# V's scratch laid out by head, partition and block, and part of the head loads and four small stores issued from GpSimd's queue

## The chip, the cores and the metric

The kernel runs on the 8 cores of one Trainium2 chip, the same program on each with its own data. The metric is the device time of the slowest core in microseconds. TensorE is called PE, VectorE DVE, ScalarE ACT, GpSimd POOL and SyncE SP. SP computes nothing; it issues DMAs. Before the change POOL issued none.

## The reference

One layer of a hybrid encoder over a prompt of 2048 rows and a sample of 64 rows with 256 cached rows. After a layer norm and one input projection the width is shared by a pooling mixer, forgetting attention in 6 heads of 64, and a Mamba-2 scan; then an output projection, a norm, a SwiGLU block and a last norm. The part around the change:

```python
def fox_attend(q, k, v, c_q, c_k, pos_q, pos_k):
    s = jnp.einsum('bqhd,bkhd->bhqk', q, k).astype(jnp.float32) * (HEAD_DIM ** -0.5)
    s = s + jnp.swapaxes(c_q, 1, 2)[..., :, None] - jnp.swapaxes(c_k, 1, 2)[..., None, :]
    s = jnp.where(pos_k[None, :] <= pos_q[:, None], s, -jnp.inf)
    p = jax.nn.softmax(s, axis=-1)
    return jnp.einsum('bhqk,bkhd->bqhd', p.astype(v.dtype), v)
...
new_state = (k, v, logf, pool_new, conv_new, h_last)   # pool_new: last 15 inputs of the pooling; conv_new: last 3 of the convolution
```

## The kernel before, in words

Each core owns 256 prompt rows (a slab) as queries and computes keys and values of all rows up to them, slab by slab (the first 360 us). It parks them in scratch in HBM: keys by channel (`k_hi_ch`, `k_lo_ch`, a number split into a high and a low part), values by row (`v_rows`, row by head by channel), written from two staging tiles `vst` (L593) by turns. Then comes the attention (about 369 to 512 us), head by head, and then the output projection and the feed-forward part, whose 37 weight pieces are streamed.

Two sets of tiles, head h in set h % 2, hold what a head needs: `kB` (high keys and four rows for the bias, by `head_keys`, L515), `qC`, `qA`, `qB` (queries), `kA` (the main key tile, high keys over low keys) and `vS` (values with ones beside them), all by `head_load` (L533). SP issues all of that in the order of its program; a wait of one DMA holds all behind it. `head_keys(h)` for h of 2 and more waits for `s_mm`, the semaphore of the scores, until head h-2 has used its keys; the values wait for `pv`. POOL clears the pads of both sets first (L719 to L733), signalled by `sets_clear`, later does one small power for each scan chunk (L739), and little else.

Between head 1 and head 2 SP stores four small tensors, the tails: `out_conv`, `out_sconv` (896 pieces of 12 bytes each) and `out_pool`, `out_spool` (256 pieces of 60 bytes each), L650 to L654, on semaphore `ends_out`.

PE's loop over 54 units n (9 to a head) does `scores(n)` (L915, L916) and `values(n - 3)` (L934). From a head's fourth unit on it also does `chunk(h + 1, m)` (L850), the scores from which the next head's row maxima come. `chunk(h, 0)` waits for all of head h's `kB` and query loads, `scores` of a head's first unit for its `kA` and maxima, `values` of a head's first unit for `vS` and for ACT having copied the last head's sums out (`copy_values`, L1323). That copy of head 0 waits for all four tails: the tile into which DVE then writes the head's output lies where the tails are read from:

```python
act.wait_ge(pv, (h + 1) * HU)
act.wait_ge(*((o_done, h) if h else (ends_out, 64)))
a.activation(o_both[:, :], bank(o_bank(h))[:, 0:MIX], ACT.Copy).then_inc(o_copied, 1)
```

Of the kernel before, what the change touches and what calls it, by code (L numbers as in the profile page):

```python
# [18 lines left out]
F32 = mybir.dt.float32  # L19
# [116 lines left out]
GROUP = {g: n for n, g in enumerate(GROUPS)}  # L136
RING = 3
# [31 lines left out]
HU = len(HEAD_UNITS)  # L169
# [49 lines left out]
def build(nc, t):  # L219

    k_hi_ch, k_lo_ch = (nc.dram_tensor(n, [FOX_W, KCOLS], F32).ap() for n in ("k_hi_ch", "k_lo_ch"))
    v_rows = nc.dram_tensor("v_rows", [KCOLS, FH, HD], F32).ap()
    c_hi_rows, c_lo_rows = (nc.dram_tensor(n, [KB * FH, P], F32).ap() for n in ("c_hi_rows", "c_lo_rows"))
    v = nc.vector
    ctx = ExitStack()
# [210 lines left out]
    def rows(tile):  # L436
        return DEC if tile == SAMPLE_T else P
# [47 lines left out]

    HI = {g: n for n, g in enumerate(g for g in GROUPS if g[1] in ("k", "q", "ck"))}

    def v_stored(tile):

        return 16 * sum(2 if j >= 14 else 1 for j in range(tile % 2, tile + 1, 2))  # L490
# [37 lines left out]
            row = raw_view(kBt[i])[HD + 2 + r:HD + 3 + r, :].rearrange("o (i t) -> o i t", t=P)  # L528
            sp.dma_start(row, scr.rearrange("(i h) t -> h i t", h=FH)[h:h + 1]).then_inc(b_in[i], 16)

    def head_load(sp, h):

        i, own = h % 2, slice(h * HD, (h + 1) * HD)  # L533
        if h == 0:
            sp.wait_ge(evac[GROUP[OWN, "q", 2] % RING], GROUP[OWN, "q", 2] // RING + 1)
        if h < 2:
            sp.wait_ge(sets_clear, 2 * h + 2)
        part, b = slice((h % 2) * HD, (h % 2) * HD + HD), h // 2
        for dst, src in ((qC[i][0:HD, 0:MIX], qst_hi), (qA[i][0:HD, :], qst_hi), (qA[i][HD:P, :], qst_hi)):
            sp.dma_start(raw_view(dst), raw_view(src)[part, b, :]).then_inc(q_in[i], 16)  # L540
        sp.dma_start(raw_view(qB[i])[0:HD, :], qst_lo[part, b, :]).then_inc(q_in[i], 16)
        for dst, scr in ((kA[i][0:HD], k_hi_ch), (kA[i][HD:P], k_lo_ch)):
            sp.dma_start(raw_view(dst)[:, 0:KUSED], scr[own, 0:KUSED]).then_inc(k_in[i], 16)
# [15 lines left out]
    def _(sp):  # L559
# [27 lines left out]
        for s in range(SLABS):  # L587
            for kind, i in slab_groups(s):
                g = GROUP[s, kind, i]
                if kind == "v":  # L590
                    sp.wait_ge(evac[g % RING], g // RING + 1)
                    row0, r = (KB - 1) * P if i == SAMPLE_T else i * P, rows(i)
                    sp.dma_start(v_rows[row0:row0 + r].rearrange("t h c -> t (h c)"), vst[i % 2][0:r, :]).then_inc(v_out[i % 2], 16)  # L593
                    if s == OWN:
                        j = i - 14
                        sp.dma_start(t["out_v"][j * P:j * P + r], vst[i % 2][0:r, :]).then_inc(v_out[i % 2], 16)
                elif kind == "k" and i == 2:
                    sp.wait_ge(evac[g % RING], g // RING + 1)
                    w = slice(s * SLAB, (s + 1) * SLAB)
                    if s == OWN:  # L600
                        for src, scr in ((raw_view(kst_hi[:, :, :]), k_hi_ch), (kst_lo[:, :, :], k_lo_ch)):
                            sp.dma_start(k_view(scr, w), src[:, :, 0:SLAB]).then_inc(k_out, 16)
                            sp.dma_start(k_view(scr, slice(SEQ + PAST, KUSED)), src[:, :, SLAB:MIX]).then_inc(k_out, 16)
                    else:
                        for src, scr in ((raw_view(kst_hi[:, :, :]), k_hi_ch), (kst_lo[:, :, :], k_lo_ch)):
                            sp.dma_start(k_view(scr, w), src[:, :, 0:SLAB]).then_inc(k_out, 16)
                    if s in CACHE_V:
                        j = CACHE_V[s]
                        sp.dma_start(v_rows[SEQ + j * P:SEQ + (j + 1) * P].rearrange("t h c -> t (h c)"),
                                     t["cache_v"][j * P:(j + 1) * P]).then_inc(cv_out, 16)  # L610
# [38 lines left out]
        sp.wait_ge(conv_done, OWN + 1)
        sp.dma_start(t["out_conv"], xr[:, :, HALO + SLAB - CHIST:HALO + SLAB]).then_inc(ends_out, 16)  # L650
        sp.dma_start(t["out_sconv"], xrs[:, :, DEC:DEC + CHIST]).then_inc(ends_out, 16)
        sp.wait_ge(evac[GROUP[OWN, "u", 1] % RING], GROUP[OWN, "u", 1] // RING + 1)
        sp.dma_start(t["out_pool"], uT[:, :, HALO + SLAB - PHIST:HALO + SLAB]).then_inc(ends_out, 16)
        sp.dma_start(t["out_spool"], uTs[:, :, DEC:DEC + PHIST]).then_inc(ends_out, 16)  # L654
# [46 lines left out]
    def _(pool):  # L701
# [725 lines left out]
    def _(dve):  # L1427
# [594 lines left out]
```

## Time and profile before

| | |
|---|---|
| median of 2 runs | 768.84 us (766.73 to 770.95) |
| the profiled execution | 766.63 us; its slowest core spans 764.8 us (the eight: 756.9 to 764.8) |
| PE busy | 701.6 us, 92% |
| DVE, ACT, POOL busy | 469.5 (61%), 265.5 (35%), 30.7 us (4%) |
| DMA | 93.04 MB in 58777 packets, 23792 of them under 512 B |
| PE 120 to 180 us | busy 59.95 of 60 us |
| PE 400 to 440 us | busy 29.09 of 40 us, granted clock 0.79 |
| PE 440 to 500 us | busy 57.79 of 60 us, clock 1.00 |

PE is nearly full but for the first 20 us, the stretch from 380 to 430 us, two norms and the end. An idle bottleneck engine is what a shorter kernel can be had from, so the reading starts at the 400 to 440 us row.

### The profile page before, as it was taken

To read this page: it belongs to the slowest core of one execution; us is meant where nothing else is said; L and a number is where in the kernel's file an instruction comes from. 1 tells how busy PE (TensorE), PEld (TensorE's weight loads), DVE (VectorE), ACT (ScalarE), POOL (GpSimd) and SP (SyncE) were. 2 spreads that over 40 slices of the span, in tenths; PEclk is the share of its full clock that TensorE was granted. 3 is DMA by queue.
4 is the path that set the end of the run, shared out by engine and by line. 5 is a ranking of instruction groups with operands and counts; after the bars stand their busy time and mean duration, and the time that the engine had idled before them with its cause. 6 is when DMAs were issued, how large, how long until landed. Compare 5 with 4: busy or idle time off the path is not lost.

```text
span 764.8 us, 12382 instructions; the slowest of 8 cores (756.9 to 764.8 us)
## 1 busy us (share of the span) xinstructions
PE 701.6 (92%) x5116; PEld 676.0 (88%) x5116; DVE 469.5 (61%) x900; ACT 265.5 (35%) x416; POOL 30.7 (4%) x51
## 2 busy tenths in 40 slices
PE   1889999999999999999985899999699999999992
PEld 1779999999999999998864787889599999999992
DVE  5669475758475872465663677686655665564435
ACT  2254242424241424234331233535534334333310
POOL 0000000000000000010200000000000000000003
PEclk9989999999999999999987799999789999999996
DMA  9851222221223112325779567774136455545401
GB/s 227 226 139 70 66 73 66 73 67 63 66 67 105 52 37 78 97 66 163 149 151 77 100 117 146 167 275 162 59 121 258 173 171 192 189 166 176 155 1 58
DMA packets 58777, 93.04 MB, mean 122 GB/s; under 512 B 23792, under 2 KB 48504, under 8 KB 52800
## 3 DMA queue, kind: packets, MB, share of 16 engines
q1 hardware_dynamic: 56768, 85.16, 39.9%
q10 hardware_dynamic: 1952, 7.08, 3.0%
q8 instruction: 41, 0.67, 0.3%
q14 instruction: 16, 0.13, 0.1%
HBM read 77.10 MB, written 13.55 MB: 119 GB/s over the span
## 4 chain that ended last, share of the span: by engine, by line
PE 80%; SPq 7%; DVE 5%; DMA 4%; ACT 2%; issue 2%; POOL 0%; ACTq 0%; DVEq 0%; POOLq 0%
PE psum L769 21%; PE psum L770 21%; PE psum L771 21%; PE psum L934 5%; DMA kB<-c_lo_rows 2%; SPq L510 2%; PE psum L764 2%; PE psum L915 1%; PE psum L850 1%; PE psum L916 1%; SPq L578 1%; PE psum L814 1%; PE psum L833 1%; DMA wv_raw<-in_w_tok 1%; PE psum L825 1%
## 5 line engine op out<-in xcount | busy, mean ns | idle before, releaser
L1817 DVE TENSOR_TENSOR s_lo<-s_raw,s_hi 128x2048 fp32r<-128x2048 f32 x37 | 84.8, 2292 | 73.7 <-ACT s_hi L1364 73.5
L1364 ACT ACTIVATE s_hi<-s_raw 128x2048 fp32r<-128x2048 f32 x35 | 67.0, 1914 | 113.4 <-PE psum L771 113.4
L769 PE MATMUL psum<-h_hi,s_hi 128*128 128x264 f32 x352 | 101.5, 288 | 1.9 <-DVE h_lo L1896 1.9
L770 PE MATMUL psum<-h_lo,s_hi 128*128 128x264 f32 x352 | 101.3, 288 | 0.0
L771 PE MATMUL psum<-h_hi,s_lo 128*128 128x264 f32 x352 | 100.9, 287 | 0.0
L769 PE MATMUL psum<-hT_hi,wx_hi 128*128 128x256 f32 (+1 forms) x320 | 94.7, 296 | 3.1 <-DVE hT_lo L1475 2.6
L770 PE MATMUL psum<-hT_lo,wx_hi 128*128 128x256 f32 (+1 forms) x320 | 92.7, 290 | 0.0
L771 PE MATMUL psum<-hT_hi,wx_lo 128*128 128x256 f32 (+1 forms) x320 | 92.7, 290 | 0.0
L769 PE MATMUL psum<-hT_hi,wk_hi 128*128 128x256 f32 (+2 forms) x248 | 74.2, 299 | 0.5 <-DVE wk_lo L1470 0.5
L771 PE MATMUL psum<-hT_hi,wk_lo 128*128 128x256 f32 (+2 forms) x248 | 72.5, 292 | 0.0
L770 PE MATMUL psum<-hT_lo,wk_hi 128*128 128x256 f32 (+2 forms) x248 | 72.4, 292 | 0.0
L769 PEld LDWEIGHTS psum<-h_hi,s_hi 128*128 128x128 f32 x352 | 67.9, 193 | 2.0 <-issue 2.0
L771 PEld LDWEIGHTS psum<-h_hi,s_lo 128*128 128x128 f32 x352 | 67.5, 192 | 0.0
L770 PEld LDWEIGHTS psum<-h_lo,s_hi 128*128 128x128 f32 x352 | 67.4, 192 | 0.0
L769 PEld LDWEIGHTS psum<-hT_hi,wx_hi 128*128 128x128 f32 x320 | 62.0, 194 | 4.0 <-DVE hT_lo L1475 2.9
L770 PEld LDWEIGHTS psum<-hT_lo,wx_hi 128*128 128x128 f32 x320 | 62.1, 194 | 0.0
L771 PEld LDWEIGHTS psum<-hT_hi,wx_lo 128*128 128x128 f32 x320 | 62.0, 194 | 0.0
L934 PE MATMUL psum<-p_exp,v 128*128 128x256 f32 (+2 forms) x228 | 56.0, 374 | 5.6 <-issue 5.6
L769 PE MATMUL psum<-wv_hi,hT_hi 128*128 128x396 f32 (+3 forms) x160 | 56.7, 355 | 3.7 <-DVE wv_lo L1470 3.7
L770 PE MATMUL psum<-wv_lo,hT_hi 128*128 128x396 f32 (+3 forms) x160 | 55.9, 349 | 0.0
L771 PE MATMUL psum<-wv_hi,hT_lo 128*128 128x396 f32 (+3 forms) x160 | 55.7, 348 | 0.0
L1593 DVE TENSOR_REDUCE mx<-psum 128x1 f32<-128x512 f32 (+1 forms) x54 | 34.9, 659 | 30.9 <-PE psum L838 20.5
(266 smaller groups left out, 1555.7 us busy)
## 6 DMA issues: line engine op xcount, KB each, us to landing
s_raw<-in_w_stream SPq DMA_DIRECT2D x37, 1024.0 KB, 4.9
xb<-in_x_win ACTq DMA_DIRECT2D x13, 512.0 KB, 3.9
w_raw<-in_w_ch SPq DMA_DIRECT2D x10, 512.0 KB, 4.1
kB<-k_hi_ch SPq DMA_DIRECT2D x6, 592.0 KB
kA<-k_hi_ch SPq DMA_DIRECT2D x6, 592.0 KB, 6.7
kA<-k_lo_ch SPq DMA_DIRECT2D x6, 592.0 KB, 8.9
v<-v_rows SPq DMA_DIRECT2D x6, 576.0 KB, 10.9
v_rows<-v_stage SPq DMA_DIRECT2D x16, 192.0 KB, 1.9
```

The costliest lines, as they stand in the source:

```text
L510: sp.dma_start(unit_raw(n), src).then_inc(first_in[FIRST_UNIT[n]] if n < PREFIX_UNITS else w_in[n % 2], 16)
L578: sp.dma_start(dst[:], src).then_inc(consts_in, 16)
L764: mm = pe.transpose(rows_bank(tile)[:, b // 4, (b % 4) * P:(b % 4) * P + r], xb[0:r, tile % 3, b * P:(b + 1) * P], ident[0:r, 0:r])
L769: pe.matmul(out, lhs[0], rhs[0], start=first, stop=False)
L770: pe.matmul(out, lhs[0], rhs[1], start=False, stop=False)
L771: return pe.matmul(out, lhs[1], rhs[0], start=False, stop=last)
L814: mm = pe.transpose(dst, cv[:, b, j * P:(j + 1) * P], ident)
L825: mm = pe.matmul(out[:, 384 + at:390 + at], lhs, dta[:, j, :], start=(m == 0), stop=(m == len(parts) - 1))
L934: mm = pe.matmul(bank(o_bank(h))[:, q0:q0 + w], vS[i][:, kb, :], p_exp[:, n % NP_RING, a:a + w], start=first, stop=last)
L1364: a.activation(s_hi[u % HR][:, :, :], s_raw[u % RR][:, :, :], ACT.Copy).then_inc(s_hi_done, 1)
L1593: v.tensor_reduce(mx[:, j, c:c + 1], bank(A_BANK[n % 2])[:, 0:w], AX.X, ALU.max).then_inc(a_red, 1)
L1817: v.tensor_tensor(s_lo[u % HR][:, :, :], s_raw[u % RR][:, :, :], raw_view(s_hi[u % HR][:, :, :]), ALU.subtract).then_inc(s_lo_done, 1)
```

## The change

- The scratch for V becomes `v_heads`, head by partition by block by channel. A V tile is stored in 6 x 128 pieces of 256 bytes, where it was 128 rows of 1536 bytes. A head's values are then one run of 4608 bytes for each partition in HBM, where they were 18 pieces of 256 bytes; in SBUF they still go to 18 places of 256 bytes. The cached values, copied from HBM to HBM, were a contiguous block and are now 768 pieces each too.
- `head_load` is cut in two. `head_queries` (four query DMAs and the two of `kA`) is issued by POOL: for heads 0 and 1 after the clearing of each set, for 2, 3, 4 ahead of the power of scan chunks 0, 1, 2, for 5 after the last of these. The values stay on SP.
- The four tails are issued by POOL, behind head 1's queries and keys and ahead of head 2's.

```diff
-    v_rows = nc.dram_tensor("v_rows", [KCOLS, FH, HD], F32).ap()
+    v_heads = nc.dram_tensor("v_heads", [FH, P, KB, HD], F32).ap()
...
+    def head_queries(pool, h):
+        i, own = h % 2, slice(h * HD, (h + 1) * HD)
         if h == 0:
-            sp.wait_ge(evac[GROUP[OWN, "q", 2] % RING], GROUP[OWN, "q", 2] // RING + 1)
+            pool.wait_ge(k_out, 16 * (2 * SLABS + 2))
+            pool.wait_ge(ckv_out, 16 * 4)
+            pool.wait_ge(evac[GROUP[OWN, "q", 2] % RING], GROUP[OWN, "q", 2] // RING + 1)
+        if h < 2:
+            pool.wait_ge(sets_clear, 2 * h + 2)
+        else:
+            pool.wait_ge(s_mm, (h - 1) * HU)
+        part, b = slice((h % 2) * HD, (h % 2) * HD + HD), h // 2
+        for dst, src in ((qC[i][0:HD, 0:MIX], qst_hi), (qA[i][0:HD, :], qst_hi), (qA[i][HD:P, :], qst_hi)):
+            pool.dma_start(raw_view(dst), raw_view(src)[part, b, :]).then_inc(q_in[i], 16)
+        pool.dma_start(raw_view(qB[i])[0:HD, :], qst_lo[part, b, :]).then_inc(q_in[i], 16)
+        for dst, scr in ((kA[i][0:HD], k_hi_ch), (kA[i][HD:P], k_lo_ch)):
+            pool.dma_start(raw_view(dst)[:, 0:KUSED], scr[own, 0:KUSED]).then_inc(k_in[i], 16)
...
-        sp.dma_start(vS[i][:, 0:KB - 1, 0:HD], v_rows[0:(KB - 1) * P, h].rearrange("(i p) c -> p i c", p=P)).then_inc(v_in[i], 16)
-        sp.dma_start(vS[i][0:DEC, KB - 1, 0:HD], v_rows[(KB - 1) * P:KUSED, h]).then_inc(v_in[i], 16)
+        sp.dma_start(vS[i][:, 0:KB - 1, 0:HD], v_heads[h, :, 0:KB - 1]).then_inc(v_in[i], 16)
+        sp.dma_start(vS[i][0:DEC, KB - 1, 0:HD], v_heads[h, 0:DEC, KB - 1]).then_inc(v_in[i], 16)
...
-                    sp.dma_start(v_rows[row0:row0 + r].rearrange("t h c -> t (h c)"), vst[i % 2][0:r, :]).then_inc(v_out[i % 2], 16)
+                    sp.dma_start(v_block(KB - 1 if i == SAMPLE_T else i, r), by_head(vst[i % 2][0:r, :])).then_inc(v_out[i % 2], 16)
...
+            head_queries(pool, i)
+        pool.wait_ge(conv_done, OWN + 1)
+        pool.dma_start(t["out_conv"], xr[:, :, HALO + SLAB - CHIST:HALO + SLAB]).then_inc(ends_out, 16)
+        pool.dma_start(t["out_sconv"], xrs[:, :, DEC:DEC + CHIST]).then_inc(ends_out, 16)
+        pool.wait_ge(evac[GROUP[OWN, "u", 1] % RING], GROUP[OWN, "u", 1] // RING + 1)
+        pool.dma_start(t["out_pool"], uT[:, :, HALO + SLAB - PHIST:HALO + SLAB]).then_inc(ends_out, 16)
+        pool.dma_start(t["out_spool"], uTs[:, :, DEC:DEC + PHIST]).then_inc(ends_out, 16)
...
         for c, (r, _, _, _) in enumerate(CHUNK):
+            head_queries(pool, c + 2)
             pool.wait_ge(ss_done, c + 1)
             g.tensor_tensor(rr[0:r, :], ssum[0:r, :], half[0:r, :], ALU.pow).then_inc(rr_done, 1)
+        head_queries(pool, FH - 1)
```

The order on the engines shows where these land. On SP, the piece from head 1's loads to the first of head 2's, before the change (line, kind, out and in with buffer numbers, shape):

```order
L526 DMA kB_111<-k_hi_ch 64x2368
L529 DMA kB_111<-c_hi_rows 1x19x128
L529 DMA kB_111<-c_lo_rows 1x19x128
L540 DMA qC_115<-qst_hi 64x320
L540 DMA qA_113<-qst_hi 64x320 x2
L541 DMA qB_114<-qst_lo 64x320
L543 DMA kA_110<-k_hi_ch 64x2368
L543 DMA kA_110<-k_lo_ch 64x2368
L550 DMA v_112<-v_rows 128x18x64
L551 DMA v_112<-v_rows 64x64
L650 DMA out_conv<-xr 896x1x3
L651 DMA out_sconv<-xrs 896x1x3
```

The same piece of SP with the change:

```order
L534 DMA kB_111<-k_hi_ch 64x2368
L537 DMA kB_111<-c_hi_rows 1x19x128
L537 DMA kB_111<-c_lo_rows 1x19x128
L568 DMA v_112<-v_heads 128x18x64
L569 DMA v_112<-v_heads 64x64
L534 DMA kB_105<-k_hi_ch 64x2368
```

Ten DMAs between head 1's and head 2's `kB` are gone from it: four of queries, two of `kA` and four tails.

On POOL before the change, from the last clear of set 0 to the first power:

```order
L733 MEMSET v_106 64x64
L719 MEMSET qB_114 4x320
L719 MEMSET qC_115 4x384
L719 MEMSET qC_115 68x64
L719 MEMSET qC_115 2x384
L726 MEMSET kB_111 64x64
L727 MEMSET kB_111 4x2432
L729 MEMSET kA_110 128x64
L730 MEMSET v_112 128x19x64
L733 MEMSET v_112 64x64
L739 TENSOR_TENSOR rr<-ssum,half 128x2 x2
```

With the change, from the last clear of set 1 on (head 0's six DMAs stand in the same way behind the last clear of set 0):

```order
L744 MEMSET v_112 64x64
L552 DMA qC_115<-qst_hi 64x320
L552 DMA qA_113<-qst_hi 64x320 x2
L553 DMA qB_114<-qst_lo 64x320
L555 DMA kA_110<-k_hi_ch 64x2368
L555 DMA kA_110<-k_lo_ch 64x2368
L748 DMA out_conv<-xr 896x1x3
L749 DMA out_sconv<-xrs 896x1x3
L751 DMA out_pool<-uT 256x1x15
L752 DMA out_spool<-uTs 256x1x15
L552 DMA qC_109<-qst_hi 64x320
```

POOL's queue now holds six DMAs for each head, and the tails lie ahead of head 2's queries there, as they did on SP.

## Rows read from the trace of the kernel before

**Rows 1.** Windows: us, each engine busy (instructions), PE clock, DMA share, GB/s

```profile
388.00:392.00 4.00, 2.33 (x8) 2.04 (x9) 3.43 (x10) 0.54 (x1) 0.00 (x0) 0.51 0.83 179
392.00:396.00 4.00, 4.00 (x17) 3.37 (x16) 1.96 (x3) 0.66 (x2) 0.00 (x0) 0.63 1.06 190
...
404.00:416.00 12.00, 6.80 (x51) 6.35 (x49) 4.48 (x9) 2.23 (x5) 0.00 (x0) 0.83 1.01 34
...
420.00:424.00 4.00, 1.85 (x7) 1.68 (x8) 1.02 (x2) 0.06 (x1) 0.00 (x0) 0.50 0.96 204
```

**Rows 2.** Timeline of PE: start, length, instruction, [idle before <- releaser]

```profile
368.75 0.41 PE L850 MATMUL psum<-kB,qC 68*128 68x384 f32 x1 [0.45 <-issue]
...
389.67 0.66 PE L850 MATMUL psum<-kB,qC 68*128 68x384 f32 x1 [2.61 <-issue]
...
402.29 0.30 PE L915 MATMUL psum<-qA,kA 128*128 128x64 f32 x1 [0.52 <-ACT qB L1298]
...
410.52 0.28 PE L916 MATMUL psum<-qB,kB 68*128 68x256 f32 x1
416.38 1.51 PE L934 MATMUL psum<-p_exp,v 128*128 128x64 f32 x6 [5.58 <-issue]
422.15 0.66 PE L850 MATMUL psum<-kB,qC 68*128 68x384 f32 x1 [4.26 <-issue]
...
437.89 0.30 PE L915 MATMUL psum<-qA,kA 128*128 128x64 f32 x1 [0.52 <-ACT qB L1298]
...
460.24 0.30 PE L915 MATMUL psum<-qA,kA 128*128 128x64 f32 x1 [0.52 <-ACT qB L1298]
...
486.63 0.42 PE L850 MATMUL psum<-kB,qC 68*128 68x384 f32 x1
```

**Rows 3.** Timeline of ACT, the copy of head 0's sums

```profile
415.84 0.44 ACT L1327 ACTIVATE head_values_and_sums<-psum 128x320 f32<-128x320 f32 x1 [7.74 <-DMA out_spool<-uTs]
```

**Rows 4.** Timeline of SP's queue: start, time SP needs, DMA

```profile
366.55 0.58 SPq L541 DMA_DIRECT2D qB<-qst_lo  x1
...
385.46 0.58 SPq L541 DMA_DIRECT2D qB<-qst_lo  x1
...
388.84 6.89 SPq L551 DMA_DIRECT2D v<-v_rows  x1
395.77 0.64 SPq L650 DMA_DIRECT2D out_conv<-xr  x1
396.45 4.06 SPq L651 DMA_DIRECT2D out_sconv<-xrs  x1
...
401.77 1.48 SPq L654 DMA_DIRECT2D out_spool<-uTs  x1
403.30 0.76 SPq L526 DMA_DIRECT2D kB<-k_hi_ch  x1
...
407.24 0.58 SPq L541 DMA_DIRECT2D qB<-qst_lo  x1
...
479.32 0.45 SPq L526 DMA_DIRECT2D kB<-k_hi_ch  x1
```

**Rows 5.** Issue to landing, us: qB of heads 0 and 1, then of head 2

```profile
DMA to landing us min/median/max: 2.1/3.1/4.1
...
qB<-qst_lo SPq DMA_DIRECT2D x1, 80.0 KB, 14.8
```

**Rows 6.** Timeline of POOL: the last clear of set 0, and those of set 1

```profile
364.50 0.15 POOL L733 MEMSET v<- 64x64 f32 x1
...
379.71 2.12 POOL L727 MEMSET kB<- 4x2432 f32 x1
...
383.28 0.15 POOL L733 MEMSET v<- 64x64 f32 x1
```

**Rows 7.** DMA issues of V: queue, count, KB each, median us to landing

```profile
v<-v_rows SPq DMA_DIRECT2D x6, 576.0 KB, 10.9
v_rows<-v_stage SPq DMA_DIRECT2D x16, 192.0 KB, 1.9
```

More of the change, by code:

```diff
@@ L486, in build, with by_head, v_block @@
     HI = {g: n for n, g in enumerate(g for g in GROUPS if g[1] in ("k", "q", "ck"))}
+    def by_head(rows):
+        return rows.rearrange("p (h c) -> p h c", c=HD)
+    def v_block(kb, r):
+        return v_heads[:, 0:r, kb, :].rearrange("h p c -> p h c")
     def v_stored(tile):
@@ L529, in head_keys, with head_load @@
             sp.dma_start(row, scr.rearrange("(i h) t -> h i t", h=FH)[h:h + 1]).then_inc(b_in[i], 16)
-    def head_load(sp, h):
+    def head_queries(pool, h):
         i, own = h % 2, slice(h * HD, (h + 1) * HD)
         if h == 0:
-            sp.wait_ge(evac[GROUP[OWN, "q", 2] % RING], GROUP[OWN, "q", 2] // RING + 1)
+            pool.wait_ge(k_out, 16 * (2 * SLABS + 2))
[11 more added lines that the diff above has]
+            pool.dma_start(raw_view(dst)[:, 0:KUSED], scr[own, 0:KUSED]).then_inc(k_in[i], 16)
+    def head_load(sp, h):
+        i = h % 2
         if h < 2:
             sp.wait_ge(sets_clear, 2 * h + 2)
[L538 to L543, printed above, removed]
         if h == 0:
@@ L591, in _ @@
                     sp.wait_ge(evac[g % RING], g // RING + 1)
-                    row0, r = (KB - 1) * P if i == SAMPLE_T else i * P, rows(i)
-                    sp.dma_start(v_rows[row0:row0 + r].rearrange("t h c -> t (h c)"), vst[i % 2][0:r, :]).then_inc(v_out[i % 2], 16)
+                    r = rows(i)
+                    sp.dma_start(v_block(KB - 1 if i == SAMPLE_T else i, r), by_head(vst[i % 2][0:r, :])).then_inc(v_out[i % 2], 16)
                     if s == OWN:
@@ L608, in _ @@
                         j = CACHE_V[s]
-                        sp.dma_start(v_rows[SEQ + j * P:SEQ + (j + 1) * P].rearrange("t h c -> t (h c)"),
-                                     t["cache_v"][j * P:(j + 1) * P]).then_inc(cv_out, 16)
+                        sp.dma_start(v_block(SEQ // P + j, P), by_head(t["cache_v"][j * P:(j + 1) * P])).then_inc(cv_out, 16)
                 if (s, kind, i) == (5, "v", 10):
@@ L648, in _ @@
         head_load(sp, 1)
[L649 to L654, printed above, removed]
         for h in range(2, 5):
@@ L1495, in heads @@
             return ap.unsqueeze(2).broadcast_to([r, SH, HD])
-        def by_head(ap):
-            return ap.rearrange("p (h c) -> p h c", c=HD)
         def taps(out, src, b, w):
```

## The prediction

> **What bounds the kernel now.** Windows over the whole span come first: PE is full in every stretch but a few, and the widest hole in mid-kernel lies between 380 and 430 us. Windows of 4 us show that its price is not idle time alone: after PE has stood still its granted clock is 0.51 at 388 us and 0.63 at 392 us, and 0.50 at 420 us, where the full clock is 1.00 [rows 1]. The timeline of PE then names four stops [rows 2]. At 368.75 us `chunk(0, 0)` starts after an idle 0.45 us, at 389.67 `chunk(1, 0)` after 2.61, at 416.38 `values` of head 1 after 5.58 (the last matmul ahead of it began at 410.52), at 422.15 `chunk(2, 0)` after 4.26.
>
> What each waited for is read from ACT and SP. The stop of 5.58 us is the tails': ACT's copy of head 0's sums sat 7.74 us until `out_spool` had landed, and PE follows it by half a microsecond [rows 3]. The stop of 4.26 is the last query DMA of head 2: issued at 407.24, landed 14.8 us later, at 422.0 [rows 4, 5]. In the same queue it lay behind the tails, issued from 395.77 on. While they drain, from 404 to 416 us, DMA moves 34 GB/s with its engines counted as busy throughout [rows 1]. The stops at 368.75 and 389.67 are query DMAs as well: `qB` issued at 366.55 + 2.1 = 368.65, and at 385.46 + 4.1 = 389.6 [rows 4, 5].
>
> What the pair of stops at 416 and 422 costs in all is read from the first `scores` of heads 1, 2 and 3, at 402.29, 437.89 and 460.24 us [rows 2]: head 1's period is 35.60 us, head 2's, which stops nowhere, 22.35. The difference is 13.25: 9.84 idle and 3.4 of slow clock. That is nearly all that the change can win. It is 1.7% of the time, under the 2% that a measurement of this kernel can tell from no change.
>
> **The change, part by part.** *SP.* For each head six DMAs leave it, some 0.6 us each, and the tails take with them 0.64 + 4.06 and what follows up to 403.30 [rows 4]. SP then stands ready for head 2's `kB` once the scores of head 0 are done, at about 400, three microseconds before now. Alone this is worth nothing, as the queries come later than `kB`.
>
> *The tails.* POOL's last clear of set 1 ends at 383.43 [rows 6]. Then come six DMAs of head 1. No row has a DMA of POOL. The nearest is SP's 0.58 us for the same DMA [rows 4], the other end POOL's longest clear, 2.12 [rows 6]; I take 0.9, nearer to the first as it is the same job. Head 1's six end at 388.8, 390.5 with the 1.7 from below. The tails thus start 5.3 us before the 395.77 of now. How long POOL needs for their 2304 pieces is the main unknown: SP needed 7.5 us (395.77 to 403.30) [rows 4], 3.3 ns a piece, and they drained over 20.1 us, until 415.84 [rows 3], 8.7 ns a piece. Slower than both cannot be excluded, and is the first rival. I take 6 ns, between the two rows: issue ends at 404.3. They drain behind head 1's `kA`, which shares the engines with its V as now, so their end moves by less than their start; between 415.8 and 410.5 I take 412. `values` of head 1 wants them at 410.8 + 1.7 + 1.3 = 413.8 (the delays of head 0, below). The 5.58 go.
>
> *Head 2's queries.* POOL can issue them from 404.3, the last leaves at 407.9, but they lie in one queue with the tails as before. Once these have drained at 412, 320 KB are left; `qB` of the heads takes 2.1 to 4.1 us [rows 5], so 415. `chunk(2, 0)` wants them at 413.8. A stop of 1.2 us stays of the 4.26. Idle stretches of 0.52 us left the clock full, the 2.61 at 389.67 was followed by 2.33 us of work at 0.51 and 4.00 at 0.63 [rows 1, 2], which is 2.6 us lost. A stop of 1.2 lies between; I take half, 1.3.
>
> *Head 0's queries.* Set 0's last clear ends at 364.65 [rows 6], SP sent its fourth query DMA off at 366.55 [rows 4], its first right after that clear. POOL's fourth leaves at 364.7 + 3.6 = 368.3, lands 2.1 later at 370.4, where it was 368.65: 1.7 us later, with V of head 0 now beside it instead of behind it. From 0 (SP's pace) to 6 (2.1 us each). PE has no cover here, `chunk(0, 0)` waits and the z products stand behind it. The stop grows from 0.45 to 2.1 us, for which again half the clock's price, 1.3, is taken.
>
> *Head 1's queries.* Their cover stays: SP sent them off at 383.6 to 385.46 behind `kB`, POOL starts at 383.5 with nothing ahead in its own queue. The last leaves 1.0 later, but no longer queues behind `kB`'s 592 KB. Taken at 0, between -1 and +2.
>
> *Heads 3 to 5* hide POOL's slower issue: head 5's `chunk` comes at 486.63, SP's `kB` for it went out at 479.32 [rows 2, 4], so 479.3 + 3.6 + 4.1 = 487.0 at worst: 0, bound 0.4. The powers of the scan chunks stand behind a head's six DMAs, 5.4 us long, issued well ahead of them: 0, and 1 if one is late.
>
> *V.* Stores go from 128 pieces to 768 each. At the tails' 8.7 ns that is 6.7 us to land for the 1.9 of now [rows 7], and a staging tile is used again two tiles on: hidden, 0. Loads land 10.9 us after issue [rows 7], SP is held 6.89 us by the DMA behind one [rows 4]. The read becomes 4608 bytes long, the write stays at 256, and nothing on PE waits for V alone: 0, from -1 to +1.
>
> The sum: -13.25 + 1.2 + 1.3 + 1.7 + 1.3 = -7.75. Against the profiled execution's 766.63 that is 758.9. The median of the two runs lies 2.2 higher, so the forecast is 761.0.
>
> Against this change stands a rule in the Trainium skill, "DMA: Bandwidth & Descriptors", section "Issuing engines are not separate DMA queues": DMAs of SP, ACT and GpSimd run on the same 16 engines, and another issuer saves only issue time. By it the tails' drain from 395.77 to 415.84 would stay as long as it is, and the sum would be that of rival 2. The trace has one issuer only in this stretch and can't decide.
>
> **The rivals.** *1, slower: POOL's generation of the tails' pieces.* POOL is in order, so head 2's queries wait for it. With X ns a piece the tails' issue ends at 390.5 + 2.304 X, `chunk(2, 0)` starts 3.6 + 3 later. It equals the 422.15 of now at X = 10.9; above, the kernel is slower, at 15 ns by some 9 us (778), at 17.6 ns by 2%. For it: 896 pieces held even SP 4.06 us, against 0.58 for 64 rows [rows 4]. Against: it must be three times SP's time. Chance 0.17.
>
> *2, the drain decides, not the queue.* The tails start draining only when head 1's `kA` and V are through, as now, and land near 415.8 again; head 2's queries follow at 419 to 422. Both stops stay, head 0's 1.7 + 1.3 come on top, SP's three are hidden: 770. For it the 34 GB/s at busy engines [rows 1]. Against: V is now issued four microseconds sooner, and the queries no longer lie behind `kB`. Chance 0.15.
>
> *3, POOL needs 1.5 us or more for each DMA.* Heads 0 and 1 are each 2.4 later, with the full clock price at head 0, and the tails start 3.6 later: 766. Busy DVE could cause it. The skill's "SBUF — State Buffer" has a section "SBUF: two separate sides", by which GpSimd can't write descriptors while DVE is in a two-port mode; by its figure of 3.1 us for a DMA so held, head 0 alone would be some 10 us late. Chance 0.12.
>
> *4, more.* Tails out at 410.5, queries in time, the clock never down, the stop at 389.67 smaller: -13.25 and up to 3 us more: 754. Chance 0.11.
>
> **How the numbers follow.** The forecast, 757 to 765, has 0.45. Rivals 1 to 4 take 0.17, 0.15, 0.12 and 0.11. Faster by over 2% means under 753.5, reached only by the end of rival 4: 0.03. Slower by over 2% means above 784.2, half of rival 1: 0.08. Within 2%: 0.89. The range from 753 to 778 leaves out 0.03 below and 0.10 above.
>
> **What would show it.** Right: no wait of ACT's L1327 for `out_spool`, head 1's period near 25 us, `chunk(0, 0)` later by 1 to 2 us with more idle ahead of it, SP at `kB` of head 2 by 402. POOL's DMAs from `qC` of head 1 to the first power tell 6 ns from 11. Wrong: a wait on PE at `chunk(2, 0)` with POOL still in the tails (rival 1) or with POOL idle (rival 2), or a head 3 to 5 that stops at its first `chunk`. If PE runs through and the time is still near 769, the lost clock was not bound to the stops.

## The result and the profile after

The changed kernel takes 777.09 us (median; the lowest 775.12), the kernel before beside it 768.32 us (765.17 to 771.31). The ratio is 1.0134, with an interval of 1.0095 to 1.0174: some 10 us slower, where 8 us less was forecast. The time lies just inside the forecast range, on the wrong side of the kernel before.

The page of the profile after, its span and its busy times:

```profile
span 779.2 us, 12383 instructions; the slowest of 8 cores (763.7 to 779.2 us)
...
PE 706.8 (91%) x5116; PEld 680.9 (87%) x5116; DVE 469.6 (60%) x900; ACT 266.0 (34%) x416; POOL 53.1 (7%) x91
```

The profiled execution took 781.03 us. POOL issues 40 DMAs now and is busy 22 us more; PE does the same 5116 matmuls in 5 us more, which is slow clock, and stands idle for the rest. The span of the median core moved from 762.0 to 771.1 us and that of the quickest from 756.9 to 763.7, so that the loss is not one core's.

The timeline of PE on core 3 (after, columns as in [rows 2]; `chunk` is L870, `scores` L935 and L936, `values` L954):

```profile
369.55 0.66 PE L870 MATMUL psum<-kB,qC 68*128 68x384 f32 x1 [4.18 <-issue]
386.40 0.27 PE L935 MATMUL psum<-qA,kA 128*128 128x64 f32 x1 [0.72 <-ACT qB L1318]
...
396.05 0.66 PE L870 MATMUL psum<-kB,qC 68*128 68x384 f32 x1 [4.54 <-issue]
408.93 0.30 PE L935 MATMUL psum<-qA,kA 128*128 128x64 f32 x1 [0.52 <-ACT qB L1318]
...
418.06 0.85 PE L954 MATMUL psum<-p_exp,v 128*128 128x64 f32 x6 [0.60 <-issue]
427.47 0.69 PE L870 MATMUL psum<-kB,qC 68*128 68x384 f32 x1 [8.56 <-DMA kB<-c_lo_rows]
...
442.33 0.30 PE L935 MATMUL psum<-qA,kA 128*128 128x64 f32 x1 [0.52 <-ACT qB L1318]
...
464.69 0.30 PE L935 MATMUL psum<-qA,kA 128*128 128x64 f32 x1 [0.52 <-ACT qB L1318]
478.58 0.69 PE L870 MATMUL psum<-kB,qC 68*128 68x384 f32 x1 [5.17 <-DMA kB<-c_lo_rows]
492.50 0.30 PE L935 MATMUL psum<-qA,kA 128*128 128x64 f32 x1 [0.19 <-ACT qB L1318]
499.91 0.41 PE L870 MATMUL psum<-kB,qC 68*128 68x384 f32 x1 [1.59 <-DMA kB<-c_lo_rows]
512.06 0.30 PE L935 MATMUL psum<-qA,kA 128*128 128x64 f32 x1 [0.52 <-ACT qB L1318]
```

Against [rows 2] the stop of 5.58 at `values` of head 1 is down to 0.60, and all the others grew: 0.45 to 4.18, 2.61 to 4.54, 4.26 to 8.56, and two new ones at heads 4 and 5. Three first `scores` of the kernel before are not among [rows 2] (timeline of PE, before):

```profile
383.36 0.27 PE L915 MATMUL psum<-qA,kA 128*128 128x64 f32 x1 [0.72 <-ACT qB L1298]
...
481.00 0.30 PE L915 MATMUL psum<-qA,kA 128*128 128x64 f32 x1 [0.19 <-ACT qB L1298]
...
497.17 0.30 PE L915 MATMUL psum<-qA,kA 128*128 128x64 f32 x1 [0.52 <-ACT qB L1298]
```

With them the difference can be split by head. The first row begins where PE stopped ahead of `chunk(0, 0)`: 368.75 - 0.45 = 368.30 before, 369.55 - 4.18 = 365.37 after.

| stretch (core 3) | before | after | difference |
|---|---|---|---|
| stop of `chunk(0, 0)` to first `scores` of head 0 | 15.06 | 21.03 | +5.97 |
| head 0's period | 18.93 | 22.53 | +3.60 |
| head 1's period | 35.60 | 33.40 | -2.20 |
| head 2's period | 22.35 | 22.36 | 0 |
| head 3's period | 20.76 | 27.81 | +7.05 |
| head 4's period | 16.17 | 19.56 | +3.39 |

The sum is +17.8. After's core 3 had reached the first stop 2.9 us earlier, so 14.9 are left, and the spans differ by 14.4. Core 3 is the worst case, with the stop at head 4 that the other seven cores don't have. The rest is seen on every core: idle times of 3.2 to 6.9 us ahead of `chunk(0, 0)`, 4.5 to 10.1 ahead of `chunk(1, 0)`, 2.7 to 8.6 ahead of `chunk(2, 0)`. The first two rows together cost 7.1 to 16.1 us on the eight cores, and head 1's period is shorter by 0.2 to 9.2. The main loss is thus at heads 0 and 1.

The stops cost slow clock as well. Windows of core 3, after, columns as in [rows 1]:

```profile
370.00:374.00 4.00, 4.00 (x14) 3.90 (x14) 1.23 (x2) 0.00 (x0) 0.00 (x0) 0.50 0.56 123
...
388.00:392.00 4.00, 3.25 (x14) 3.06 (x14) 3.79 (x9) 1.78 (x4) 2.12 (x5) 0.52 1.04 184
...
396.00:400.00 4.00, 3.95 (x14) 3.41 (x15) 1.28 (x3) 0.60 (x1) 2.53 (x4) 0.50 0.78 158
400.00:404.00 4.00, 4.00 (x21) 3.38 (x20) 2.40 (x4) 1.20 (x2) 0.00 (x0) 0.77 0.01 0
```

Behind the stops at 369.55 and 396.05 PE is full, but at a granted clock of 0.50, its 1.2 GHz level, where [rows 1] show 0.51 and 0.63 around and behind the shorter stop of `chunk(1, 0)`. The row from 388 stands ahead of the stop that ends at 396.05: the clock was down before it. Of the +5.97 in the table 3.73 is idle time, and the other 2.2 can be put down to slow clock; of the +3.60 it is 1.93 and 1.7.

Now the queues. POOL's timeline, after:

```profile
364.01 0.54 POOL L553 DMA_DIRECT2D qB<-qst_lo  x1
...
389.57 0.55 POOL L555 DMA_DIRECT2D kA<-k_lo_ch  x1
395.17 0.95 POOL L748 DMA_DIRECT2D out_conv<-xr  x1 [5.06 <-issue]
...
397.24 1.29 POOL L752 DMA_DIRECT2D out_spool<-uTs  x1
...
408.83 0.56 POOL L553 DMA_DIRECT2D qB<-qst_lo  x1
```

SP's queue, after:

```profile
361.66 0.40 SPq L568 DMA_DIRECT2D v<-v_heads  x1
...
386.68 0.48 SPq L568 DMA_DIRECT2D v<-v_heads  x1
...
408.19 0.58 SPq L537 DMA_DIRECT2D kB<-c_lo_rows  x1
```

And from issue to landing (DMA issues, after, in turn head 0's `qB`, the last of the tails, `qB` of all six heads):

```profile
qB<-qst_lo POOLq DMA_DIRECT2D x1, 80.0 KB, 5.4
...
out_spool<-uTs POOLq DMA_DIRECT2D x1, 15.0 KB, 20.2
...
qB<-qst_lo POOLq DMA_DIRECT2D x6, 80.0 KB, 7.3
```

Three things are to be seen. POOL is not a slow issuer: 0.51 to 0.57 us for a load, 3.4 us for the four tails (395.17 to 398.53). SP needed 7.5 for them on this core [rows 4], but 2.7 to 3.6 on six of the eight. Head 0's queries were sent off in good time and still landed 3.3 us later than in [rows 5] (5.4 us for 2.1), because head 0's V now left SP two microseconds ahead of them (361.66 against 364.01), where it had stood behind them in one queue. At head 1 it is the same (V at 386.68). And `out_spool` lands at 397.24 + 20.2 = 417.4, where it was 415.84 [rows 3]. On this core ACT still waits for it (timeline of ACT, after):

```profile
417.52 0.44 ACT L1347 ACTIVATE head_values_and_sums<-psum 128x320 f32<-128x320 f32 x1 [2.76 <-DMA out_spool<-uTs]
```

The wait is 2.76 us instead of 7.74 only because PE itself is 6.6 us later at head 1 (408.93 for 402.29).

Core 3 is one of only two cores where ACT waits for the tails now (core 6 waits 0.42 us). Core 0, after: the last tail's landing time, ACT's copy, and `chunk(2, 0)`:

```profile
out_spool<-uTs POOLq DMA_DIRECT2D x1, 15.0 KB, 11.0
```

```profile
413.86 0.44 ACT L1347 ACTIVATE head_values_and_sums<-psum 128x320 f32<-128x320 f32 x1 [0.27 <-PE psum L954]
```

```profile
423.35 0.66 PE L870 MATMUL psum<-kB,qC 68*128 68x384 f32 x1 [6.43 <-issue]
```

Here `out_spool` was issued at 396.50 and landed at 407.5, ACT did not wait for it, and head 2's `qB`, issued at 407.66, still took 15.6 us and stopped PE for 6.43. Core 5 is alike (407.7 and 8.04).

The chain of waits names the last releaser of the stops at heads 2, 4 and 5 (start, length, what):

```profile
408.19 19.23 DMA kB<-c_lo_rows
...
464.17 14.37 DMA kB<-c_lo_rows
...
491.99 7.48 DMA kB<-c_lo_rows
```

This is the smallest load of a head, one row of 9.5 KB in 19 pieces of 512 bytes, on SP's queue. The chain of the kernel before has it once, at head 2, with 15.48 us, in the middle of the drain; heads 4 and 5 have no tails beside them.

### The profile page after: what moved, and what is told of

Read it like the earlier page. It is cut to its first block, busy times and chain, and to the rows that moved or that the text cites. A ratio compares the mean times of both kernels' runs of the same rounds, so it can differ in the third digit from the quotient of the medians.

```text
span 779.2 us, 12383 instructions; the slowest of 8 cores (763.7 to 779.2 us)
## 1 busy us (share of the span) xinstructions
PE 706.8 (91%) x5116; PEld 680.9 (87%) x5116; DVE 469.6 (60%) x900; ACT 266.0 (34%) x416; POOL 53.1 (7%) x91
## 4 chain that ended last, share of the span: by engine, by line
PE 79%; DMA 7%; DVE 5%; SPq 4%; issue 3%; ACT 2%; ACTq 0%; DVEq 0%
PE psum L789 21%; PE psum L790 20%; PE psum L791 20%; DMA kB<-c_lo_rows 5%; PE psum L954 4%; PE psum L870 2%; PE psum L935 2%; PE psum L784 2%; SPq L518 1%; PE psum L936 1%; SPq L596 1%; PE psum L834 1%; PE psum L853 1%; DMA wv_raw<-in_w_tok 1%; PE psum L845 1%
## 5 line engine op out<-in xcount | busy, mean ns | idle before, releaser
L954 PE MATMUL psum<-p_exp,v 128*128 128x256 f32 (+2 forms) x228 | 56.8, 379 | 0.6 <-issue 0.6
```

Source lines behind the costliest of these rows:

```text
L954: mm = pe.matmul(bank(o_bank(h))[:, q0:q0 + w], vS[i][:, kb, :], p_exp[:, n % NP_RING, a:a + w], start=first, stop=last)
```

## The experiments

Three readings were to be told apart. *The drain*: the tails take as long whoever issues them, and hold every other transfer meanwhile. *Company*: the loads of a head now go side by side instead of in the order in which PE wants them. *POOL*: its issue or its descriptors are slow. All kernels compute the full output. All were timed in five rounds, in three groups, each beside its own runs of the kernel before, whose medians were 772.7, 771.56 and 774.13 us; so only ratios are compared.

| kernel | ratio to before | interval |
|---|---|---|
| `v_alone` | 0.9979 | 0.9946 to 1.0013 |
| `tails_alone` | 1.0042 | 1.0011 to 1.0074 |
| `queries_alone` | 1.0102 | 1.0054 to 1.0150 |
| `v_behind_queries` | 1.0071 | 1.0037 to 1.0106 |
| `tails_packed` | 0.9802 | 0.9762 to 0.9842 |
| `changed_packed` | 0.9984 | 0.9954 to 1.0014 |
| `tails_early` | 1.0007 | 0.9978 to 1.0036 |
| `rows_on_pool` | 1.0054 | 1.0020 to 1.0088 |
| `packed_with_v` | 0.9789 | 0.9743 to 0.9835 |
| `changed_mended` | 0.9829 | 0.9787 to 0.9871 |
| `conv_packed` | 0.9776 | 0.9735 to 0.9817 |

### The change in its three parts

**`v_alone`**, the kernel before with V's layout:

```diff
-    v_rows = nc.dram_tensor("v_rows", [KCOLS, FH, HD], F32).ap()
+    v_heads = nc.dram_tensor("v_heads", [FH, P, KB, HD], F32).ap()
...
-        sp.dma_start(vS[i][:, 0:KB - 1, 0:HD], v_rows[0:(KB - 1) * P, h].rearrange("(i p) c -> p i c", p=P))
+        sp.dma_start(vS[i][:, 0:KB - 1, 0:HD], v_heads[h, :, 0:KB - 1])
```

> The kernel before with V's new scratch layout alone. The theory so far (the loss comes from moving the queries, not from the layout): within 2 us of the kernel before (768.3), heads' loads landing as before, store of a V tile landing in 2.3 us instead of 1.9 and hidden. The rival (the 768 pieces a store disturb the slabs of the first 360 us, where some cores of the changed kernel reach their first chunk 2 to 4 us later than before): 771 to 773.

Measured 0.9979, an interval that holds 1. The four stops stay. Of the DMA issues, the loads and the stores, for [rows 7]:

```profile
v<-v_heads SPq DMA_DIRECT2D x6, 576.0 KB, 9.7
v_heads<-v_stage SPq DMA_DIRECT2D x16, 192.0 KB, 2.3
```

768 pieces of 256 bytes land in 2.3 us where 128 of 1536 bytes took 1.9, and the load gains 1.2 us, for which nothing waits. The layout is neither the loss nor a gain that can be measured.

**`tails_alone`**, the kernel before with the tails on POOL, behind the clearing of set 1:

```diff
             pool.wait_ge(sets_clear, 2 * i + 2)
+        pool.wait_ge(conv_done, OWN + 1)
+        pool.dma_start(t["out_conv"], xr[:, :, HALO + SLAB - CHIST:HALO + SLAB]).then_inc(ends_out, 16)
...
+        pool.dma_start(t["out_spool"], uTs[:, :, DEC:DEC + PHIST]).then_inc(ends_out, 16)
```

> The kernel before with the four tails alone moved to GpSimd's queue, behind the last clear of set 1. The theory (the tails only hurt what lies behind them in the same queue): they are issued at about 384 instead of 396, run beside head 1's loads, land by 405; the stops at 416 us (5.6) and most of that at 422 us (4.3) go with their slow clock: 756 to 760. The rival (their drain is the engines', and they slow whatever runs beside them): the stop at chunk(1, 0) grows from 2.6 to 5 us or more, and the time is 765 to 768.

Measured 1.0042. Timeline of PE, core 6 (the slowest), then one of its windows, then its DMA issues:

```profile
408.06 0.66 PE L850 MATMUL psum<-kB,qC 68*128 68x384 f32 x1 [21.28 <-issue]
```

```profile
394.00:398.00 4.00, 0.00 (x0) 0.00 (x0) 0.00 (x0) 0.00 (x0) 0.00 (x0) 0.50 0.93 20
```

```profile
qB<-qst_lo SPq DMA_DIRECT2D x1, 80.0 KB, 22.8
...
out_spool<-uTs POOLq DMA_DIRECT2D x1, 15.0 KB, 25.4
```

The stops at 416 and 422 are gone, and in their place `chunk(1, 0)` stands for 21.28 us (13.7 to 21.3 on the eight cores). POOL issued the four in 3.4 us, from 383.61 on, yet they land 17 to 25 us later, and head 1's queries, in SP's queue and not behind them, take 22.8 us for the 4.1 of [rows 5]. In this window no compute engine works, the DMA engines count as busy, and 20 GB/s move. Both expected times were missed (1.0042 of 768.32 is 771.5), and the stop is the rival's and larger. Another queue neither shortens the drain nor shields the other loads from it.

Where the drain sits is not shown. In the changed kernel the tails of core 3 are out from 395.17 to 417.4, yet its row from 400 to 404 above has the DMA engines at a share of 0.01 and 0 GB/s; every core has such a hole. And on cores 0 and 5 head 2's loads were late although their own tails had landed. So a busy DMA share is no sign that fits every case of it, and what the other loads wait for stays open.

The Trainium skill's "DMA: Bandwidth & Descriptors", section "Issuing engines are not separate DMA queues", has DMAs of all issuers on the same 16 engines, with nothing saved but issue time; that moving the tails gained nothing agrees with it (1.0042).

**`queries_alone`**, the kernel before with `head_queries` alone, tails and V as they were:

```diff
-    def head_load(sp, h):
+    def head_queries(pool, h):
...
-            sp.dma_start(raw_view(dst), raw_view(src)[part, b, :]).then_inc(q_in[i], 16)
+            pool.dma_start(raw_view(dst), raw_view(src)[part, b, :]).then_inc(q_in[i], 16)
```

> The kernel before with the query and main key tile loads alone on GpSimd's queue; V's layout and the tails as before. The theory (heads 0 and 1: V runs beside the queries instead of behind them; heads 2, 4, 5: the two bias rows of kB, 38 small pieces on one DMA engine, take turns with GpSimd's large packets): chunk(0, 0) idle 4 us, chunk(1, 0) 4.5 to 6, chunk of head 2 as late as before or later, 775 to 785. The rival (the layout or the tails cause the loss): within 2 us of 768.

Measured 1.0102, most of the loss by itself. Its idle times: `chunk(0, 0)` 2.8 to 4.8 us, `chunk(1, 0)` 4.8 to 13.4, `chunk(2, 0)` 1.1 to 11.3. On its slowest core (timeline of PE, core 1):

```profile
409.22 0.66 PE L867 MATMUL psum<-kB,qC 68*128 68x384 f32 x1 [13.44 <-issue]
```

At `chunk(2, 0)` the bias row is named as the last releaser here too (3.31 us on this core), with V in its old layout and the tails on SP.

### Which company costs what

**`v_behind_queries`**, the changed kernel, V of heads 0 and 1 behind the landed queries:

```diff
+        if h < 2:
+            sp.wait_ge(q_in[i], 16 * 4)
         sp.dma_start(vS[i][:, 0:KB - 1, 0:HD], v_heads[h, :, 0:KB - 1])
```

> The changed kernel, but SP issues V of heads 0 and 1 only after the head's queries have landed. The theory (V beside the queries makes them late): idle ahead of chunk(0, 0) falls from 4.2 to about 1 us, ahead of chunk(1, 0) from 4.5 to 3 us, heads 2 and 4 keep their waits for the bias rows of kB: 768 to 772, some 6 to 8 us under the changed kernel's 777. The rival (GpSimd's path is simply slower to land): both idles stay at 4 us, 777.

Measured 1.0071, for 1.0134 (the intervals touch). By that ratio it is 773.8 us, above the expected 768 to 772, although the idle times came out as expected. Timeline of PE, core 6:

```profile
370.91 0.41 PE L872 MATMUL psum<-kB,qC 68*128 68x384 f32 x1 [0.99 <-issue]
392.44 0.66 PE L872 MATMUL psum<-kB,qC 68*128 68x384 f32 x1 [2.43 <-issue]
421.92 1.51 PE L956 MATMUL psum<-p_exp,v 128*128 128x64 f32 x6 [7.98 <-DMA v<-v_heads]
430.58 0.69 PE L872 MATMUL psum<-kB,qC 68*128 68x384 f32 x1 [7.14 <-DMA kB<-c_lo_rows]
```

The first two stops are back to nearly the 0.45 and 2.61 of before (0.7 to 1.1 and 2.0 to 3.6 on the eight cores), so these two were V's company. Now V of head 1 meets the tails on some of the cores and is late itself; the drain has only changed its victim.

**`rows_on_pool`**, the changed kernel with the bias rows of `kB` on POOL, ahead of the queries, counted by a semaphore of their own:

```diff
-            sp.dma_start(row, scr.rearrange("(i h) t -> h i t", h=FH)[h:h + 1]).then_inc(b_in[i], 16)
...
+            pool.dma_start(row, scr.rearrange("(i h) t -> h i t", h=FH)[h:h + 1]).then_inc(r_in[i], 16)
```

> The changed kernel with the two bias rows of kB (38 pieces of 512 bytes a head) issued by GpSimd ahead of the head's queries, on a semaphore of their own. The theory (on SP they take turns with GpSimd's packets on one DMA engine and land last): no more stop that ends with the bias rows at heads 2, 4 and 5, chunk(2, 0) then waits for qB, 2 to 4 us sooner: 772 to 775 where the changed kernel has 777. The rival (the rows are late because everything is): same time as the changed kernel, and chunk(2, 0) no earlier.

Measured 1.0054, as expected. No core stops for a bias row any more, and at head 4 none for over 1.1 us; `chunk(2, 0)` still stops on six cores, for 2.1 to 5.7 us. The DMA issues:

```profile
kB<-c_lo_rows POOLq DMA_DIRECT2D x6, 9.5 KB, 5.7
```

The row that took 19.2, 14.4 and 7.5 us at heads 2, 4 and 5 behind `kB` on SP, with POOL's `kA` beside it, takes 5.7 in the median ahead of it. That its lateness comes from place and company and not from its form alone is shown; how an engine shares its time between two queues no run here shows. The Trainium skill's "DMA: Bandwidth & Descriptors", section "Queues, rings and completion order", says that each engine goes round its queues packet by packet, which would let large packets of one queue stretch a row of the other.

### The drain itself

**`tails_early`**, the kernel before with the tails on POOL ahead of the clearing of set 1, some 15 us earlier than in `tails_alone`:

```diff
             pool.wait_ge(sets_clear, 2 * i + 2)
+            if i == 0:
+                pool.wait_ge(conv_done, OWN + 1)
+                pool.dma_start(t["out_conv"], xr[:, :, HALO + SLAB - CHIST:HALO + SLAB]).then_inc(ends_out, 16)
...
+                pool.dma_start(t["out_spool"], uTs[:, :, DEC:DEC + PHIST]).then_inc(ends_out, 16)
```

> The kernel before, with the tails (not packed) issued by GpSimd ahead of the clearing of set 1, so at about 369 us beside head 0's main key tile and V. The theory (the drain holds all DMAs beside it): head 0's keys and V are late by up to 15 us, so a stop of several us at head 0's first scores or values, but none at 416 and 422: 762 to 772. The rival (only what is behind them in their queue waits): no new stop, 756.

Measured 1.0007. Now V of head 0 is the victim (timeline of PE, core 5):

```profile
396.29 1.55 PE L935 MATMUL psum<-p_exp,v 128*128 128x64 f32 x6 [7.47 <-DMA v<-v_rows]
```

It lands 23.3 us after its issue. Three places for the tails (395, 384 and 369 us) thus gave the same time within 0.4%: wherever they go, a load of a head is in flight, and one stop takes the place of another.

**`tails_packed`**, the kernel before, POOL copies the tails into one small tile, and SP stores them in 128 rows of 84 or 120 bytes each, 512 pieces for 2304:

```diff
+    tails = sb("tails", [P, 2 * CB * CHIST + 4 * PHIST])
...
-        sp.dma_start(t["out_conv"], xr[:, :, HALO + SLAB - CHIST:HALO + SLAB]).then_inc(ends_out, 16)
+            sp.dma_start(t[name].rearrange("p b c -> p (b c)"), tails[:, at:at + n]).then_inc(ends_out, 16)
...
+        g.tensor_copy(tails[:, 0:nt].rearrange("p (b c) -> p b c", c=CHIST), xr[:, :, HALO + SLAB - CHIST:HALO + SLAB]).then_inc(tails_in, 1)
```

> The kernel before, with GpSimd first copying the four tails side by side into one small tile, so that SP stores each as 128 rows of 84 or 120 bytes: 512 pieces instead of 2304, at the same place of SP's queue. The theory (what costs is the drain of 2304 small writes, which holds every DMA beside or behind it, whichever queue issues it): the tails land within 5 us, the stops at 416 and 422 us and their slow clock go: 756 to 760 where the kernel before has 768. The rival (the place in the queue is what costs): within 3 us of the kernel before.

Measured 0.9802, 15 us faster than before and some 3 us better than expected. DMA issues and timeline of PE, both of core 3:

```profile
out_spool<-tails SPq DMA_DIRECT2D x1, 15.0 KB, 2.6
```

```profile
405.49 0.30 PE L923 MATMUL psum<-qA,kA 128*128 128x64 f32 x1 [0.52 <-ACT qB L1306]
...
428.22 0.30 PE L923 MATMUL psum<-qA,kA 128*128 128x64 f32 x1 [0.52 <-ACT qB L1306]
```

The same bytes by the same queue at the same place in the program land in 2.6 us instead of 14.1 (415.84 less the 401.77 of [rows 4]). Nothing stops for more than 0.96 us in head 1's period, which is 428.22 - 405.49 = 22.73 us. The stop of `chunk(1, 0)` stays (1.1 to 4.2).

**`conv_packed`**, the same with the two convolution tails alone:

```diff
-        sp.wait_ge(tails_in, 4)
+        sp.wait_ge(tails_in, 2)
...
+        sp.dma_start(t["out_pool"], uT[:, :, HALO + SLAB - PHIST:HALO + SLAB]).then_inc(ends_out, 16)
+        sp.dma_start(t["out_spool"], uTs[:, :, DEC:DEC + PHIST]).then_inc(ends_out, 16)
```

> The kernel before with only the two convolution tails packed: 256 pieces of 84 bytes instead of 1792 of 12, while the 512 pieces of 60 bytes stay. One theory of the drain (each piece costs the same): 768 pieces are left of 2304, they land in about 7 us, the stops at 416 and 422 all but go: 757 to 761. The other (something of the two pooling tails makes the drain): they still land 10 us or more after issue and the stops stay: 764 or more.

Measured 0.9776, below the expected range. DMA issues:

```profile
out_spool<-uTs SPq DMA_DIRECT2D x1, 15.0 KB, 4.2
```

The 512 pieces of 60 bytes may stay; the drain is that of the 1792 pieces of 12 bytes. That every piece costs the same is refuted as well, as the last tail was expected after about 7 us. Packing makes these pieces both larger and fewer (256 of 84 bytes), and no run separates the two.

**`packed_with_v`** is `tails_packed` with V's layout, the two diffs above together:

```diff
+    v_heads = nc.dram_tensor("v_heads", [FH, P, KB, HD], F32).ap()
+    tails = sb("tails", [P, 2 * CB * CHIST + 4 * PHIST])
```

> The kernel before with the tails packed and V's new layout; all loads and stores on SP. The theory (the layout is worth nothing by itself): within 3 us of tails_packed, so 0.977 to 0.984 of the kernel before. The rival (longer reads of V help once the tails are out of the way): 3 us or more under tails_packed, 0.976 or less. Together with changed_packed it gives the price of the queries and kA on GpSimd's queue: the theory says 12 to 16 us.

Measured 0.9789; the three packed kernels can't be told apart. It is also what the next kernel is held against.

### The queries on POOL without the drain

**`changed_packed`**, the changed kernel with packed tails, stored by POOL:

```diff
+            pool.dma_start(t[name].rearrange("p b c -> p (b c)"), tails[:, at:at + n]).then_inc(ends_out, 16)
```

> The changed kernel with the tails packed in the same way, still issued by GpSimd. The theory: the stop at chunk(2, 0) shrinks from 5 to 8 us on most cores to what the bias rows of kB leave, the stops of heads 0 and 1 stay at 4 to 6 us: 765 to 770, so still 6 us or more above tails_packed. The rival (the queries on GpSimd's queue cost nothing by themselves): as tails_packed.

Measured 0.9984. Nothing but the issuer of queries, `kA` and tails, and the order that comes with it, lies between it and `packed_with_v`, and that costs 0.9984 - 0.9789 = 0.0195, 15 us (two groups of runs, each against its own kernel before; against `tails_packed`, of its own group, it is 0.0182). Timeline of PE, core 1:

```profile
372.23 0.66 PE L878 MATMUL psum<-kB,qC 68*128 68x384 f32 x1 [3.13 <-issue]
...
400.22 0.66 PE L878 MATMUL psum<-kB,qC 68*128 68x384 f32 x1 [5.98 <-issue]
```

The stops at heads 0 and 1 stand with the drain gone, and at head 4 six cores wait 0.85 to 2.0 us for a bias row. `chunk(2, 0)` waits for no transfer.

**`changed_mended`** has all three at once on the changed kernel: packed tails, V of heads 0 and 1 behind the queries, bias rows on POOL:

```diff
+            sp.wait_ge(q_in[i], 16 * 4)
...
+            pool.dma_start(row, scr.rearrange("(i h) t -> h i t", h=FH)[h:h + 1]).then_inc(r_in[i], 16)
...
+            pool.dma_start(t[name].rearrange("p b c -> p (b c)"), tails[:, at:at + n]).then_inc(ends_out, 16)
```

> The changed kernel with three mends: the tails packed, V of heads 0 and 1 behind the landed queries, the bias rows of kB on GpSimd ahead of the queries. The theory (these three interactions are all of the loss): chunk(0, 0) idle about 1 us, chunk(1, 0) 3 us, no stop at heads 2 to 5; 755 to 760, equal to tails_packed within 4 us. The rival (GpSimd's queue has a price of its own): 764 or more, with the stops of heads 0 and 1 at 3 and 5 us.

Measured 0.9829. Timeline of PE, its slowest core, 1:

```profile
371.65 0.66 PE L883 MATMUL psum<-kB,qC 68*128 68x384 f32 x1 [2.26 <-DMA qB<-qst_lo]
```

Queries and keys are still issued by POOL. The two mends of company together brought back 0.9984 - 0.9829 = 0.0155 of the 0.0195 that the queries on POOL cost; packing helps the kernel before as much and is no part of that loss. Some 3 us are left against `packed_with_v` of the same group (0.9789): the intervals overlap, but all five fast times (759.2 to 761.7) lie above the four of `conv_packed` (756.1 to 757.6), and each core stops 1.9 to 2.3 us ahead of `chunk(0, 0)`, where `packed_with_v` stops 0.4 at most. Company is thus most of the loss. Whether the rest is the bias rows ahead of the queries or a price of POOL's queue, no run takes apart.

## Why the prediction was wrong, point by point

- **What bounded the kernel: right, and its size too.** "That is nearly all that the change can win", 13.25 us for the pair of stops. With the tails' drain taken away, head 1's period fell from 35.60 to 22.73 and the kernel by 15 us. But this is what packing wins, not what the change does.
- **"Between 415.8 and 410.5 I take 412" for the tails' landing, and that head 2's loads come in 3 us behind them: the step that failed.** On core 3 the tails landed at 417.4. The 6 ns a piece of POOL's issue were far too many (3.4 us for 2304 pieces, 1.5 ns), yet that did not help: POOL, held 5.06 us ahead of `out_conv`, began at 395.17 and not at 390.5, and the tails took 22.2 us from there, where they had taken 20.1. On six cores ACT no longer waited for the tails, as forecast, and `chunk(2, 0)` stopped all the same, also where they landed at 407.5. So the stop of 5.58 went (0.60 is left on core 3), and the other, of which 1.2 was to stay, did not. Rival 2 named this, "the drain decides, not the queue": `chunk(2, 0)` waits, with POOL idle. It had a chance of 0.15, although the 34 GB/s at busy engines stood in [rows 1]. Its 770 us does not follow from its own terms (768.84 + 1.7 + 1.3 is 771.8), and was too low by the two points below. The rule beside the forecast, that another issuer saves only issue time, was put aside with "can't decide"; weighing it as a mechanism of this kernel would have set the -13.25 to near 0.
- **"415" for head 2's queries: wrong with it.** `qB` went out at 408.83 and landed 15.2 us later, at 424.0, 6.6 us behind the tails and not 3. That alone would have been a stop of some 5 us, and the bias row made it 8.56. With packed tails, still on POOL (`changed_packed`), the same `qB` takes 6.5 to 8.0 us on the eight cores and stops nothing.
- **"Head 1's queries: taken at 0, between -1 and +2", and head 0's +1.7: the order within a queue was overlooked.** The text said that V would lie "beside it instead of behind it" and gave that no price. The issue was cheaper than the 0.9 us assumed (0.51 to 0.57); the landing was dearer, 3.3 us at each head on core 3 (5.4 for 2.1 and 7.4 for 4.1). The two stretches together cost 5.97 + 3.60 = 9.6 us, where 1.7 + 1.3 was put down. `v_behind_queries` takes these stops away. This is the larger part of the loss on most cores.
- **"Heads 3 to 5: 0, bound 0.4": wrong at head 4.** Only the queries' cover was looked at, not the last to land of the seven transfers that `chunk` waits for. On SP's queue alone the bias rows stood ahead of `kA`; beside POOL's `kA` they come in last. It cost core 3 7 to 10 us; on most cores it was only head 2's. In `rows_on_pool` these stops are gone, and it is 0.8% below the changed kernel, each against its own kernel before. Not every stop of this kind needs POOL: core 3 of `tails_packed`, with all loads on SP, stops 2.62 us at head 5.
- **V: 0, right** (0.9979).
- **Rivals 1 and 3 fell.** POOL issued the tails in 3.4 us, and no DMA took 1.5 us of it. What spoke for rival 1, 896 pieces that held SP for 4.06 us, was misread: `out_conv` has 896 pieces too and took 0.64 [rows 4], and on six of the eight cores SP spent 0.65 to 0.67 on `out_sconv`. The 4.06 is a wait of SP and no cost by the piece. At head 1 POOL's loads went out one in 0.5 us with DVE 3.79 of 4 us busy (the window from 388). This is no test of the Trainium skill's "SBUF — State Buffer", section "SBUF: two separate sides", which names a copy from SBUF to SBUF as what puts DVE into a two-port mode: DVE's nine instructions there were one copy out of PSUM and eight with two inputs.
- **The clock: right in kind.** Slow stretches came with the stops; they cost more, some 2.2 and 1.7 us at heads 0 and 1 on core 3, where 1.3 and nothing were put down.

In sum, on core 3, head 1's -13.25 + 1.2 + 1.3 became -2.20, the 1.7 + 1.3 of heads 0 and 1 became +9.6, and the 0 of heads 3 to 5 became +10.4.

## What to carry to other kernels

The order of DMAs within one queue acted as a priority here, and splitting the queue gave it up: before a critical load is moved to another issuer, list what will then run beside it, and look at the smallest transfer that the same wait counts. The stall behind a slow store was cured at the store (few pieces, packed by an idle engine) and not by another issuer. Where one DMA lands late although little moves, test whether the other queues are held too before its queue is blamed. And read a wait on several cores: one core's hold looked like an issue cost here.

## What was not expected of the hardware

- 1792 pieces of 12 bytes, 21 KB in all, keep the loads of both queues waiting (22.8 us for `qB` in `tails_alone`, with 20 GB/s moved); without them the kernel is 15 us or more shorter. For part of that time the profile can show the DMA engines idle (0.01 from 400 to 404 us in the changed kernel). 512 pieces of 60 bytes land in some 4 us (`conv_packed`), 768 of 256 bytes in 2.3 us (`v_alone`). The price is thus not one by the piece.
- POOL and SP issue about equally fast: 0.51 to 0.57 us for a load where SP took 0.58, and 0.95 and 1.14 us for 896 pieces, where SP took 0.64 when it was not held [rows 4].
- POOL stood 5.06 us ahead of `out_conv` in the changed kernel, behind head 1's six loads, and only 0.47 in `tails_alone`, with no DMA of its own ahead. It is so on every core, for 4.7 to 11.7 us, longest on the two cores where `chunk(1, 0)` stopped longest (1 and 4), and 2.3 to 4.1 us in `v_behind_queries`. So it grows with the lateness of these loads; room in POOL's queue would fit, but no run isolates it.
